# Pooled means moved behind two score additions, and a rebuilt launch, in a one-core transformer trunk layer

**Profiler page.** How to read it: one execution, slowest core, us unless ns; L and a number is a source line. 1 busy time by engine, 2 the same in 40 slices (tenths; PEclk the granted TensorE clock), 3 DMA queues, 4 the chain that set the end, 5 groups by cost and what they waited for, 6 DMA issues and landing times.

```text
span 1401.2 us, 17410 instructions
## 1 busy us (share of the span) xinstructions
PE 1380.9 (99%) x6560; PEld 1152.2 (82%) x6560; DVE 979.7 (70%) x1356; ACT 652.8 (47%) x925; POOL 416.8 (30%) x454
## 2 busy tenths in 40 slices
PE   6999999999999999999999999999999999999997
PEld 4888888888888888888888888888888888888886
DVE  7899777776399935564688797655656736447688
ACT  7523778877532133112436764444334535343251
POOL 1023655645663000000035236334344200001225
PEclk9999999999999999999999999999999999999999
DMA  9985465565564233653702645443446978466371
GB/s 344 334 278 145 152 188 178 164 185 158 194 199 155 91 105 132 217 162 120 267 4 112 218 144 195 158 155 136 146 158 223 313 260 293 165 224 234 106 232 74
DMA packets 159083, 256.42 MB, mean 183 GB/s; under 512 B 11352, under 2 KB 81422, under 8 KB 159000
## 3 DMA queue, kind: packets, MB, share of 16 engines
q1 hardware_dynamic: 144152, 204.97, 43.9%
q0 software_dynamic: 14848, 50.34, 10.7%
HBM read 182.36 MB, written 68.71 MB: 179 GB/s over the span
## 4 chain that ended last, share of the span: by engine, by line
PE 90%; DVE 5%; ACT 2%; SPq 1%; issue 1%; DMA 1%; DVEq 0%; ACTq 0%
PE ps L2175 23%; PE ps L2176 23%; PE ps L2177 23%; PE ps L2341 12%; PE ps L2381 2%; PE ps L2406 2%; PE ps L2391 2%; DVE bn L1424 1%; DVE mid L1871 1%; DMA ada<-in_w_ada_dram 1%; PE ps L2282 1%; PE ps L2276 1%; PE ps L2277 1%; DVE mix_tmp L1864 1%; ACT mix_tmp L961 1%
## 5 line engine op out<-in xcount | busy, mean ns | idle before, releaser
L1995 DVE TENSOR_TENSOR part_lo<-k_raw,part_hi 128x1024 fp32r<-128x1024 f32 x112 | 148.0, 1351 | 57.1 <-ACT part_hi L938 53.9
L2176 PE MATMUL ps<-part_lo,part_hi 128*128 128x512 f32 (+1 forms) x460 | 176.4, 383 | 0.0
L2177 PE MATMUL ps<-part_hi,part_lo 128*128 128x512 f32 (+1 forms) x460 | 176.4, 383 | 0.0
L2175 PE MATMUL ps<-part_hi 128*128 128x512 f32 (+1 forms) x460 | 176.4, 383 | 0.0
L2175 PE MATMUL ps<-act_hi,w_hi 128*128 128x512 f32 (+1 forms) x448 | 171.6, 383 | 0.0
L2177 PE MATMUL ps<-act_hi,w_lo 128*128 128x512 f32 (+1 forms) x448 | 170.9, 382 | 0.0
L2176 PE MATMUL ps<-act_lo,w_hi 128*128 128x512 f32 (+1 forms) x448 | 170.9, 382 | 0.0
L938 ACT ACTIVATE part_hi<-k_raw 128x1024 fp32r<-128x1024 f32 x112 | 116.3, 1059 | 111.6 <-DMA k_raw<-tw_scratch 50.5
L1418 DVE TENSOR_TENSOR w_lo<-w_raw,w_hi 128x1024 fp32r<-128x1024 f32 x51 | 67.0, 1315 | 57.5 <-ACT w_hi L938 57.5
L2176 PEld LDWEIGHTS ps<-part_lo,part_hi 128*128 128x128 f32 x460 | 86.5, 188 | 17.1
L2175 PEld LDWEIGHTS ps<-part_hi 128*128 128x128 f32 x460 | 86.5, 188 | 17.0
(11 more groups left out here) (294 smaller groups left out, 3264.2 us busy)
## 6 DMA issues: line engine op xcount, KB each, us to landing
k_raw<-h_scratch SPq DMA_DIRECT2D x112, 256.0 KB, 4.4
w_raw<-in_w_in_dram SPq DMA_DIRECT2D x41, 512.0 KB, 4.6
ada<-in_w_ada_dram SPq DMA_DIRECT2D x8, 2048.0 KB, 10.7
tw_rows<-in_w_ff_dram POOLq DMA_DIRECT2D x64, 256.0 KB, 4.1
tw_scratch<-tw_sum POOLq DMA_DIRECT2D x32, 512.0 KB, 3.4
h_scratch<-h_sum POOLq DMA_DIRECT2D x64, 256.0 KB, 3.0
k_raw<-tw_scratch SPq DMA_DIRECT2D x64, 256.0 KB, 5.4
pair_raw<-in_w_ff_dram SPq DMA_DIRECT2D x13, 1024.0 KB, 6.4
```

The costliest lines, as they stand in the source:

```text
L1995: nc.vector.tensor_tensor(part_lo[s][:, :, :], k_raw[rs][:, :, :], f(part_hi[s][:, :, :]), ALU.subtract)\
L2175: nc.tensor.matmul(out, sh, mh, start=first, stop=False)
L2176: nc.tensor.matmul(out, sh, ml, start=False, stop=False)
L2177: return nc.tensor.matmul(out, sl, mh, start=False, stop=last)
```

**Old kernel.**

- time, median of 3 runs: 1403.06 us (1402.67 to 1403.11)
- profiled execution: its time, its span: 1402.95 us, 1401.2 us
- TensorE (PE) busy: 1380.9 us, 99% of the span
- VectorE (DVE) busy: 979.7 us, 70%
- ScalarE (ACT) busy: 652.8 us, 47%
- PE busy in 0 to 10 us, 10 to 20, 20 to 30, 30 to 40: 0.00, 9.23, 10.00, 8.74 us
- PE busy in 140 to 160 us: 19.49 of 20.00 us
- PE busy in 1390 to 1401.2 us: 3.85 of 11.20 us
- DMA in 10 to 20, 20 to 30, 30 to 40 us: 381, 348, 370 GB/s

**Computes.**

```python
c_act = jax.nn.silu(c)
mod = (c_act @ w_ada[l] + b_ada[l])[:, None, :]                 # 1024 x 6144 weights, 12 chunks of 512 columns
sh_m, sc_m, g_m, sh_f, sc_f, g_f = jnp.split(mod, 6, axis=-1)
u = layer_norm(x) * (1 + sc_m) + sh_m
z = u @ w_in[l]
z_pool, z_q, z_k, z_v, z_conv, z_gate = jnp.split(z, IN_SPLITS, axis=-1)
# pool_mixer: for windows 2, 4, 8, 16 over 64 channels each
outs.append((cs - cs_lag) / count - xg)                         # mean of the window minus the token
y_attn = chunk_attention(z_q, z_k, z_v, rel_bias[l]) @ w_br_attn[l]
```

**Modification.** At the launch the additions of epsilon, the square roots and the reciprocals are taken for groups of one, two, two, two and one tiles instead of tile by tile. VectorE takes row 4 of chunk 0 as well, so TensorE takes rows 5 to 7. The third chunk in the code's order (chunk 2) is loaded in four transfers of two rows instead of two of four rows, each with a semaphore; two of these are semaphores that also serve other loads, so the load of chunk 1 now waits until the last piece of chunk 2 has landed, and the load of the third block of w_in waits for the second piece. `mixer_columns(0)` moves ahead of `cut_lo(0)` on VectorE, ScalarE saves the last transposed tile before its first `cut_hi`, transpose 5 moves behind a row of chunk 0 on TensorE, and one matmul that only keeps TensorE active is left out. Later, ScalarE's rounding of chunk 11 moves behind a copy of a projection. The two halves of `pool_means(1)` move from ahead of the attention to behind `add_scores` of steps 2 and 5.

```diff
...
 N_SENT = ST - 2
+GROUPS = (slice(0, 1), slice(1, 3), slice(3, 5), slice(5, 7), slice(7, 8))
 GATE_CHUNKS = (4, 5, 10, 11)
...
+        LATE_PIECES = (ada_in[2], third_in, ada_end_in[2], ada_in[1])
+
         def w_parts(n):
...
                 if n == 2:
+                    sp.wait_ge(third_in, 16)
                     sp.wait_ge(z_done, 6)
...
             def load_ada(i):
+                if i == 1:
+                    sp.wait_ge(ada_in[1], 16)
                 if i == 3:
...
                     sp.wait_ge(partial_done, i - 2)
-                if i < 4:
+                if i == 2:
+                    for n, piece_in in enumerate(LATE_PIECES):
+                        ks = slice(2 * n, 2 * n + 2)
+                        sp.dma_start(ada[2][:, ks, :], ada_view[:, ks, i * HALF:(i + 1) * HALF]).then_inc(piece_in, 16)
+                elif i < 4:
                     load_ada_half(i, 0)
...
                 if n == 2:
-                    act.wait_ge(third_in, 16)
+                    act.wait_ge(third_in, 32)
                     act.wait_ge(z_done, ST)
...
-            for i in range(ST):
-                take_root(i, i)
-                if i >= 1:
-                    norm(i - 1, i - 1, mid[:, i - 1, :])
-                if i >= 2:
-                    save_tile(i - 2)
+            def roots(tiles):
+                act.wait_ge(var_done, tiles.stop)
+                nc.scalar.activation(rstd[:, tiles], rstd[:, tiles], ACT.Sqrt).then_inc(std_done, tiles.stop - tiles.start)
+
+            def norms(tiles):
+                for t in range(tiles.start, tiles.stop):
+                    norm(tiles.stop - 1, t, mid[:, t, :])
+
+            roots(GROUPS[0])
+            norms(GROUPS[0])
+            save_tile(0)
+            roots(GROUPS[1])
+            norms(GROUPS[1])
+            save_tile(1)
+            roots(GROUPS[2])
+            norms(GROUPS[2])
+            save_tile(2)
+            save_tile(3)
+            roots(GROUPS[3])
+            norms(GROUPS[3])
+            roots(GROUPS[4])
+            save_tile(4)
+            save_tile(5)
             act.wait_ge(norm_ready, ST)
...
             copy(ada_row, ps[0:1, 0, :]).then_inc(head_sb_done, 1)
+            save_tile(ST - 1)
             cut_hi(0)
-            save_tile(ST - 1)
             cut_hi(1)
...
                     nc.scalar.activation(c_sig[:, 0:1], c_sig[:, 0:1], ACT.Exp)
-                if r in (3, 4):
-                    cut_sum_hi(7 + r)
+                if r == 3:
+                    cut_sum_hi(10)
                 for h in range(2 if r < 4 else 1):
                     take_half(0, r, h)
+                if r == 4:
+                    cut_sum_hi(11)
                 if r % 2:
...
-            def stats(src, t):
+            def moments(src, t):
...
                 link(nc.vector.bn_aggr(mean_var[:, t, :], bn[:, :]))
+
+            def stats(src, t):
+
+                moments(src, t)
                 nc.vector.tensor_scalar_add(rstd[:, t:t + 1], mean_var[:, t, 1:2], EPS).then_inc(var_done, 1)
...
-                if k % 4 == 0 or (i, k) == (3, 1):
-                    dve.wait_ge((ada_in, ada_end_in)[k // 4][i % 3], 16 * (i // 3 + 1))
+                if i == 2 and k % 2 == 0:
+                    dve.wait_ge(LATE_PIECES[k // 2], 16)
+                elif i != 2 and (k % 4 == 0 or (i, k) == (3, 1)):
+                    dve.wait_ge((ada_in, ada_end_in)[k // 4][i % 3], 16 * (i // 3 + 1 + ((i, k) == (1, 0))))
                 out, row, scalar = total[i][:, :], ada[i % 3][:, k, :], c_act[:, k:k + 1]
...
                                                          op0=ALU.mult, op1=ALU.add)
-                if k == (3 if i == 0 else 7):
+                if k == (4 if i == 0 else 7):
                     ins.then_inc(partial_done, 1)
...
-            for t in range(ST):
-                dve.wait_ge(x_in[t], 16)
-                stats(mid[:, t, :], t)
-                if t >= 1:
-                    scale_bias(t - 1, t - 1)
-            for k in range(4):
+            def variances(tiles):
+                nc.vector.tensor_scalar_add(rstd[:, tiles], mean_var[:, tiles, 1], EPS)\
+                    .then_inc(var_done, tiles.stop - tiles.start)
+
+            def scale_biases(tiles):
+                dve.wait_ge(std_done, tiles.stop)
+                link(nc.vector.reciprocal(rstd[:, tiles], rstd[:, tiles]))
+                nc.vector.scalar_tensor_tensor(out=neg_mean[:, tiles], in0=mean_var[:, tiles, 0], scalar=-1.0,
+                                               in1=rstd[:, tiles], op0=ALU.mult, op1=ALU.mult)\
+                    .then_inc(norm_ready, tiles.stop - tiles.start)
+
+            for n, tiles in enumerate(GROUPS):
+                for t in range(tiles.start, tiles.stop):
+                    dve.wait_ge(x_in[t], 16)
+                    moments(mid[:, t, :], t)
+                    if n >= 1 and t == tiles.start:
+                        scale_biases(GROUPS[n - 1])
+                variances(tiles)
+            for k in range(5):
                 add_row(0, k)
-            scale_bias(ST - 1, ST - 1)
+            scale_biases(GROUPS[4])
...
-                dve.wait_ge(ada_in[i % 3], 16 * (i // 3 + 1))
+                dve.wait_ge(ada_in[i % 3], 16 * (i // 3 + 1 + (i % 3 == 1)))
                 if i >= 8:
...
                 add_row(2, k)
+            mixer_columns(0)
             cut_lo(0)
-            mixer_columns(0)
             cut_lo(1)
...
+                for half in range(2):
+                    pool_half(c, half)
+
+            def pool_half(c, half):
                 dve.wait_ge(means_summed, 4 * c + 4)
-                for half in range(2):
-                    rows = slice(64 * half, 64 * half + 64)
-                    z, total = z_pool[rows, c, 16:SEQ], mid[rows, 3 + half, 16:SEQ]
-                    nc.vector.scalar_tensor_tensor(out=z, in0=total, scalar=inv_count[rows, c, 15:16], in1=z,
-                                                   op0=ALU.mult, op1=ALU.subtract).then_inc(pooled_done, 1)
+                rows = slice(64 * half, 64 * half + 64)
+                z, total = z_pool[rows, c, 16:SEQ], mid[rows, 3 + half, 16:SEQ]
+                nc.vector.scalar_tensor_tensor(out=z, in0=total, scalar=inv_count[rows, c, 15:16], in1=z,
+                                               op0=ALU.mult, op1=ALU.subtract).then_inc(pooled_done, 1)
...
                     cut_sum_lo(11)
-            pool_means(1)
...
                     add_scores(a)
+                if a in (2, 5):
+                    pool_half(1, a // 5)
                 if half_of(a - 1):
...
                 for k in ks:
-                    ins = nc.tensor.matmul(ps[0:1, 0, :], c_act[:, k:k + 1], ada[0][:, k, :], start=k == 4, stop=k == 7)
+                    ins = nc.tensor.matmul(ps[0:1, 0, :], c_act[:, k:k + 1], ada[0][:, k, :], start=k == 5, stop=k == 7)
                 return ins
...
             bias_columns(1)
-            transpose_x(5)
             pe.wait_ge(head_sb_done, 2)
             pe.wait_ge(ada_end_in[0], 16)
-            late_rows((4, 5))
+            late_rows((5,))
+            transpose_x(5)
             transpose_x(6)
...
                                  start=False, stop=False)
-            keep_active(1)
             sum_columns(2)
...
```

**Estimate beforehand.** The prediction took the kernel to be bound by TensorE's nearly gapless stream, whose start waits for bytes arriving. It summed 1403.06 + 0.1 (launch) - 0.4 (attention) = 1402.8 us, range 1401.5 to 1404.1 us.

**Outcome.** The edit hardly moved the run time (+0.25%).

The changed kernel takes 1406.56 us (median of 12 runs, 1406.21 to 1407.29), against 1403.20 us for the kernel before in the same runs (12 runs, 1402.67 to 1403.51): a ratio of 1.0025 with a 95% interval of 1.0018 to 1.0032, or 3.4 us more. The forecast was 1402.8 us, with a range up to 1404.1 us.

A forecast was written before the change was run, and what follows sets the result against it.

The forecast's parts named there:

- TensorE has almost no gaps after the launch: From the first low-part matmuls on, the kernel's end moves only with that stream's start (35.47 us before) and few stalls.
- Grouping takes 0.9 us out of the statistics: At the launch, grouped statistics save VectorE perhaps 0.9 us in all; launch moves -0.5 to +0.8 us, likeliest +0.1.
- The launch is limited by bytes arriving, not by the statistics: Launch: `act_lo` at 34.10 us follows chunk 1 rows that waited for a transfer issued at 21.44 us, taking 11.45 us.
- Chunk 2 in four pieces: At the launch, rows follow their pieces' arrival, so the first shift and scale columns may come 0.4 to 1 us sooner.
- The fifth row of chunk 0: At the launch, this extra row on VectorE gives back most of the grouping's gain, about 0.75 us.
- A later load of chunk 1: At the launch, chunk 1's load waits for chunk 2's last piece, which may open a small hole in transfers; no size.
- Both low parts behind the columns: At the launch, both `cut_lo` of 1.22 us follow the columns, bringing VectorE to chunk 1's rows at about 33 us.
- The pooled means behind the score additions: Attention: the 0.49 us TensorE wait goes, -0.4 us; each half delays a reciprocal about half a microsecond, hidden by projections.
- The strongest way to the other side: Stream starts 1.5 us later, pooled halves stall two steps 0.9 us each, 0.4 us still gained: 1406.0 us, slower by 0.21%.

**Why the prediction was wrong.**

The main cause of the measured outcome, 3.4 us more, is that the grouped statistics make VectorE wait 4.15 us for ScalarE. In the changed kernel the square roots of a group stand in ScalarE's order behind the save of one or two transposed tiles. The first save waits 2.12 us for TensorE and then copies for 1.02 us. VectorE, which takes the group's reciprocals after only one more tile, stands still 1.47, 1.40 and 1.28 us. With the grouped statistics alone put into the kernel before, it took 1406.68 us, as much as the whole change (1406.56 us, against 1403.20 us before). With the statistics taken tile by tile in the changed kernel it took 1404.33 us, and with the groups kept and only the roots moved forward on ScalarE 1404.39 us. So 2.2 of the 3.4 us go when the roots come early, and about 1.2 us stay. That remainder is mostly the fifth row of chunk 0 on VectorE: with this row back on TensorE as well, the time was 1402.90 us (on a second chip, where the kernel before took 1403.43 us). The costs don't add up, since the grouping alone costs 3.6 us: a part of each delay falls into the other.

- **TensorE has almost no gaps after the launch, so the end moves with the start of the low-part matmuls: right.** They start 4.31 us later (39.78 against 35.47 us), one stall of 0.49 us went, and the span grew by 3.7 us.
- **Grouping takes 0.9 us out of the statistics at no cost, and the launch moves by -0.5 to +0.8 us, likeliest +0.1 us: this is the step that failed.** The launch moved by 4.31 us. The work did shrink by about 0.9 us: the rows of chunk 0 start 3.25 us later with 4.15 us of waits, and the difference is 0.9 us. But I counted VectorE's instructions and never followed what they wait for; the waits stood in the sum at nothing. A reciprocal needs a root from ScalarE, and the diff shows a `save_tile` between one group's norms and the next group's roots, where the loop before took the roots of tiles 1 and 2 both ahead of the save of tile 0. With this order and the rows of the kernel before, the wait could have been forecast: transpose 0 takes TensorE from 10.2 to about 12.1 us and the save takes 1.02 us, so the next roots come near 13.1 us, while VectorE has finished the statistics of its next tile at 12.1 us. That is about 1 us in the first of three places. The Trainium skill, PSUM — Partial Sum Buffer, section "Engine vs sequencer instructions", says that ScalarE's and VectorE's queues are strict FIFO; the trace agrees, with roots of 0.20 us taken at 13.05 us whose variances were ready near 10.4 us.
- **The launch is limited by bytes arriving, not by the statistics: right of the kernel before, by 0.55 us, and no longer so after the change.** The first row of chunk 1 waited 0.55 us for its transfer before; that was the room at this place. In the changed kernel VectorE reaches this row at 37.23 us instead of 32.91 us, with the data there.
- **Chunk 2 in four pieces brings the shift and scale columns 0.4 to 1 us sooner: this had no row behind it.** In the kernel before VectorE took the eight rows of chunk 2 one after another, from 23.53 to 29.59 us, without a wait for a transfer. With four pieces, the statistics tile by tile and row 4 of chunk 0 on TensorE, it took them from 23.36 to 29.56 us, and the columns came at 30.70 instead of 31.00 us.
- **The fifth row of chunk 0 gives most of the gain back, about 0.75 us: under-sized.** With the statistics tile by tile, putting this row back on TensorE took the time from 1404.33 to 1402.90 us, 1.4 us, measured on two chips whose medians for the kernel before were 1403.10 and 1403.43 us. The low-part matmuls started 2.0 us earlier. The row itself is about 0.8 us of it, and 0.3 us is an earlier start of VectorE in that execution. Most of the rest is TensorE's clock: the sums of chunk 2 took 1.05 us at a granted clock of 1.00, and 1.77 us where it had fallen.
- **A later load of chunk 1 may open a hole: it did not matter.** The load was issued at 26.29 us instead of 21.44 us. With the statistics tile by tile and the row back on TensorE, where it was issued at 26.19 us, VectorE took the first row of chunk 1 at 33.12 us without waiting, right behind its low parts.
- **Both low parts behind the columns bring VectorE to chunk 1 at about 33 us, as before: right once nothing else is late, though not tried alone.** VectorE now idles 1.15 us before the columns and takes both low parts (2.35 us) after them. In the kernel with the row back the low-part matmuls still start at 35.66 us, 0.19 us after the kernel before.
- **The pooled means behind the score additions take away the wait of 0.49 us and stall nothing: right in the changed kernel, nearly so alone.** In the changed kernel the wait went and the halves delayed no step for TensorE. With this move alone in the kernel before, the half behind step 2 delayed a reciprocal by 0.57 us and TensorE waited 0.25 us for the probabilities. It took 1402.76 us against 1403.10 us, a difference that its interval (0.9988 to 1.0006) does not settle.
- **The strongest way to the other side, 1406.0 us, came near the measured time by luck.** It looked for 1.5 us in a late load and 0.9 us in each of two attention steps. Neither happened; the time went into waits for roots, which it did not have.

What stays open is how the remaining 1.2 us of the tile-by-tile kernel divides between the row, the clock and the order of the low parts, since the low parts were not moved alone.

**What to carry to other kernels.**

When a step is regrouped across engines, write down for each new wait which instruction of the other engine ends it, and what stands ahead of that instruction in the other engine's order. Here a root of 0.2 us behind the save of a transposed tile cost VectorE 1.3 to 1.5 us in each of three places. Put the short instruction that another engine waits for ahead of the long one that itself has to wait.

A wait of TensorE among its small matmuls, just before the critical ones, can cost more than its own length, since the clock can fall behind it: in the tile-by-tile kernel the sums behind a wait of 1.58 us took 1.77 us instead of 1.05 us. So look at the granted clock before leaving out a matmul that only keeps the engine active. With it put back the low parts started about 0.9 us earlier in one kernel, and with the wait shortened to 0.28 us it was not needed.

**What the hardware showed that I had not expected.**

The granted clock fell in the launch of four kernels and not in that of four others. With the statistics tile by tile and a wait of TensorE of 1.58 us ahead of the sums of chunk 2 it was 0.52 in 31 to 38 us; with the matmul put back and a wait of 0.94 us it was 0.76 in the same stretch; with row 4 back on TensorE and a wait of 0.28 us it stayed at 1.00 over 30 to 40 us. In the changed kernel (a wait of 0.90 us) it was 0.61 in 36 to 40 us, which cost little there, as the low parts were late anyway (the first four low-part matmuls took 1.39 us instead of 1.17 us).

The length of that one wait does not decide it alone. With the groups kept and the roots moved forward there was no wait ahead of the sums, one of 0.86 us ahead of the first high-part matmul, and 0.76 in 31 to 38 us. And a wait of 0.97 us in the kernel before and of 1.22 us in the one with row 4 back, both ahead of the first low-part matmuls and behind eight matmuls of 512 columns, left the clock at 1.00. What TensorE did before a wait differed as well; the runs don't tell which of the two matters more.

At a granted clock of 0.50 (33 to 37 us of the tile-by-tile kernel), matmuls of 512 columns followed each other at 0.43 us, and at the full clock at 0.23 us. The Trainium skill, TensorE: Matmul & The Clock Gate, section "Wait — 56ns, not 53.3ns?", gives 426.7 ns at 1.2 GHz and 215.7 ns at 2.4 GHz for this size; the first agrees with the trace, the second is a little under it.
